# An encoder layer with a state-space scan: one direction's decay differences on GpSimd, and extra transposes on TensorE

### Which function is being tuned?

```
p = rms_norm(x) @ w_in                       # q, k, v, z, xbc, dt, memory queries
A = windowed_gqa(q, k, v, sink)              # |i - j| <= 128
B = ssd_bidirectional(z, xbc, dt)            # forward and backward chunked scans
C = memory_attention(mq, mk, mv)             # 4 heads into 256 memory tokens
x = x + concat(A, B, C) @ w_out
x = x + W_down(silu(g) * u),  [g, u] = conv3(rms_norm(x) @ w_ffn_up)
```

```
def segsum_exp(a):
    cs = cumsum(a, axis=-1)
    diff = cs[..., :, None] - cs[..., None, :]
    return exp(where(tril, diff, -inf))
...
    lmat = segsum_exp(a)
    cb = einsum('bclgn,bcsgn->bcgls', cf, bf)
    y_diag = einsum('bcgls,bcgels,bcsgep->bclgep', cb, lmat, xf)
```

### What does the change do?

In the scan the second direction's differences are taken by one GpSimd subtraction over 128x1024, and ScalarE rectifies them with one instruction in place of eight. TensorE gets 22 transposes per tile whose result nobody reads (4, 9 and 9 in three places of the tile), in a PSUM tile of its own. Behind the last transposes of the memory attention it gets 36 more, into a tile that is no longer read.

```diff
@@ memory, TensorE, at the end
             o_t(NT - 1)
+            pe.wait_ge(S["qcopy"], NT)
+            for _ in range(36):
+                T.transpose(q_ps[:, 0], ident[:, :], ident[:, :])
@@ ssm_forward
+        spare = b.ps("sf_spare", [P, P])
@@ TensorE
+            def fill(n):
+                for _ in range(n):
+                    T.transpose(spare[:, :], ident[:, :], ident[:, :])
...
                     m = T.transpose(m_ps[:, g], xc[:, s, (4 + g) * P:(5 + g) * P], ident[:, :])
                 m.then_inc(S["turn"], 1)
+                fill(4)
...
                 m.then_inc(S["off"], 1)
+                fill(9)
                 pe.wait_ge(S["bcopy"], t + 1)
...
                     turn_back(t - 2, s, before(t, 3))
+                fill(9)
@@ GpSimd
+            def difference(t, s):
+                pool.wait_ge(S["acs"], t + 1)
+                pool.wait_ge(rows_loaded[s], loaded_value(t, s))
+                if not before(t, 1):
+                    pool.wait_ge(S["m"], 2 * t)
+                g.tensor_tensor(drop[:, 1], bc(acs_t[:, s, NS:2 * NS].unsqueeze(2), [P, NS, P]), rows[:, s, 1],
+                                ALU.subtract).then_inc(S["sub"], 1)
             def body(t, s):
+                difference(t, s)
                 pool.wait_ge(S["xcopy"], t + 1)
@@ ScalarE
                     if d == 0:
                         act.wait_ge(rows_loaded[s], loaded_value(t, s))
-                    if not before(t, 1):
-                        act.wait_ge(S["m"], 2 * t - 1 + d)
-                    for h in range(NS):
-                        m = a.activation(drop[:, d, h], rows[:, s, d, h], ACT.Relu, scale=-1.0,
-                                         bias=acs_t[:, s, d * NS + h:d * NS + h + 1])
+                        if not before(t, 1):
+                            act.wait_ge(S["m"], 2 * t - 1)
+                        for h in range(NS):
+                            m = a.activation(drop[:, d, h], rows[:, s, d, h], ACT.Relu, scale=-1.0,
+                                             bias=acs_t[:, s, d * NS + h:d * NS + h + 1])
+                    else:
+                        act.wait_ge(S["sub"], t + 1)
+                        m = a.activation(drop[:, d], drop[:, d], ACT.Relu)
                     m.then_inc(S["drop"], 1)
```

### What did one profiled run look like?

One profiled execution on the slowest core, in us unless ns is written; L12 is line 12 of the kernel. 1 busy time (PEld: TensorE's weight loads), 2 busy tenths in 40 slices (PEclk: granted clock), 3 DMA queues, 4 the chain that ended last, 5 costly groups with the idle time before them and its releaser, 6 DMA issues. The chain is left out here.

```text
span 2051.4 us, 28235 instructions
## 1 busy us (share of the span) xinstructions
PE 1934.8 (94%) x10246; PEld 1661.2 (81%) x10246; DVE 1407.9 (69%) x1989; ACT 727.4 (35%) x1384; POOL 229.2 (11%) x250
## 2 busy tenths in 40 slices
PE   4999999999786999988899979999999999999998
PEld 3887888878686899977788868888888888888886
DVE  6664678545665788867232579788878888677975
ACT  5121122211674666744001343322322333254443
POOL 2000386430233001000000000000000000000000
PEclk7999999999767999989999989999999999999999
DMA  5433323323444111223521212222222222576453
GB/s 185 113 93 99 107 95 112 109 74 120 166 167 169 42 42 42 94 94 142 191 92 36 108 51 83 72 67 68 67 67 67 67 67 67 179 251 201 135 178 98
DMA packets 141609, 219.47 MB, mean 107 GB/s; under 512 B 11536, under 2 KB 77872, under 8 KB 140208
## 3 DMA queue, kind: packets, MB, share of 16 engines
q1 hardware_dynamic: 112240, 174.45, 26.4%
q10 hardware_dynamic: 29248, 43.41, 6.0%
HBM read 160.58 MB, written 57.24 MB: 106 GB/s over the span
## 5 line engine op out<-in xcount | busy, mean ns | idle before, releaser
L665 PE MATMUL pj_bank<-pj_whi,act_hi 128*128 128x512 f32 x400 | 159.6, 399 | 0.0
L665 PE MATMUL pj_bank<-pj_whi,act_lo 128*128 128x512 f32 x400 | 155.9, 390 | 0.0
L665 PE MATMUL pj_bank<-pj_wlo,act_hi 128*128 128x512 f32 x400 | 155.8, 389 | 0.0
L1103 ACT ACTIVATE at_pr<-at_sm,at_nm 128x385 f32<-128x385 f32 (+1 forms) x160 | 91.9, 575 | 71.6 <-DVE at_nm L1173 55.1
L1238 PEld LDWEIGHTS at_ops<-at_v,at_pt 128*128 128x128 f32 x832 | 112.2, 192 | 2.5 <-DVE at_pt L1156 2.0
L1238 PE MATMUL at_ops<-at_v,at_pt 128*128 128x64 f32 (+1 forms) x832 | 111.4, 266 | 1.0 <-DVE at_pt L1156 0.9
L1173 DVE CUSTOM_DVE_ANT_0 at_sm<-at_sps,at_mask,at_nsink 128x384 f32<-128x384 f32 (+1 forms) x160 | 90.0, 563 | 28.0 <-PE at_sps L1254 13.0
L2848 PE MATMUL fd_xps<-h_hi,ff_blo 128*128 128x256 f32 x352 | 99.6, 283 | 0.0
L2848 PE MATMUL fd_xps<-h_lo,ff_bhi 128*128 128x256 f32 x352 | 99.6, 283 | 0.0
L2848 PE MATMUL fd_xps<-h_hi,ff_bhi 128*128 128x256 f32 x352 | 99.4, 282 | 0.0
L665 PEld LDWEIGHTS pj_bank<-pj_whi,act_lo 128*128 128x128 f32 x400 | 75.1, 188 | 16.1
(11 more groups left out here) (356 smaller groups left out, 5526.6 us busy)
## 6 DMA issues: line engine op xcount, KB each, us to landing
fd_raw<-scratch_act SPq DMA_DIRECT2D x95, 256.0 KB, 2.9
ff_raw<-w_up SPq DMA_DIRECT2D x42, 512.0 KB, 4.7
pj_raw<-w_in SPq DMA_DIRECT2D x28, 512.0 KB, 3.8
scratch_act<-ff_gate SPq DMA_DIRECT2D x22, 640.5 KB, 3.2
sf_rows<-scratch_acs_rows SPq DMA_DIRECT2D x10, 1024.0 KB, 7.3
wo_raw<-w_out SPq DMA_DIRECT2D x16, 512.0 KB, 3.8
scratch_proj<-hd_pieces ACTq DMA_DIRECT2D x30, 256.0 KB, 2.0
fd_w<-w_down SPq DMA_DIRECT2D x15, 512.0 KB, 3.9
```

Of the source, the lines that this page charges most:

```text
L665: m = nc.tensor.matmul(out, left(a, k), right(c, k), start=(k == 0 and i == 0), stop=(k == KC - 1 and i == 2))
L1103: nc.scalar.activation(pr[:, h % 4, 0:w], sm[:, h, 0:w], ACT.Exp, bias=nm[:, s, h:h + 1], scale=-1.0, accum_out=rowsum[:, s, h:h + 1]).the ...
```

### What were the times without the change?

| | |
|---|---|
| time, median of 3 runs | 2047.41 us (2046.14 to 2049.0) |
| profiled execution | 2053.42 us, span 2051.4 us |
| TensorE, VectorE, ScalarE, GpSimd busy, share of the span | 94%, 69%, 35%, 11% |
| one rectifier of 128x128, x160 in the scan, median | 386 ns |
| one GpSimd product of 128x512, x20 in the scan, median | 1470 ns |
| granted TensorE clock, 536 to 548, 548 to 560, 560 to 572, 572 to 584 us | 0.50, 0.93, 0.50, 0.93 |
| granted TensorE clock, 980 to 985 and 985 to 990 us | 0.67, 1.00 |

### Faster or slower?

Run time went down by 0.76%.

The changed kernel takes 2032.41 us (median of 4 runs, 2032.11 to 2033.37) against 2048.2 us before: a ratio of 0.9924, 95% interval 0.991 to 0.9938, or 15.6 us less (12.7 to 18.4). The spread of the kernel before is wide: in 25 runs beside the experiments it took between 2039.07 and 2053.36 us.

A forecast was written before the change was run, and what follows sets the result against it. TensorE was taken to bound every second tile of the forward scan, at the low clock. Nine tiles saving 10.5 us and the output projection some 1 us made 11.5 us together, giving 2036 us, range 2028 to 2047 us.

The forecast's parts named there:

- the clock: Forward scan: with fillers TensorE has almost no idle time, so its clock, alternating between 0.50 and 0.93, is expected to stay up.
- GpSimd's part: Forward scan: GpSimd gains about 2.5 us in waiting time, ScalarE swaps 2.43 us for 1.0; loosens a fast tile slightly.
- The 36 transposes: Behind the memory attention: 4.7 us of fillers fit in a 6.39 us TensorE gap before the output projection, saving some 1 us.
- The sum of the tiles: Forward scan: tiles of 10.3 to 11.2 us instead of 12.1 on average; nine tiles save 8 to 16 us, likeliest 10.5.
- 7.2 us of TensorE's own work: Scan tile at full clock: about 7.2 us, half of what the slow tile's rows add up to; 10.1 us with fillers.
- The short tile of before: Forward scan before the change: a fast tile of 10.7 us or so, from a 13.5 us slow tile and a 24 us pair.
- The way to the other side: Scan: clock still falls every second tile, fillers cost 0.26 us each, five tiles grow some 3 us: 2062 us; chance of slower 0.09.

### Why was the prediction right, and where its sum was wrong?

The forecast was 2036 us with a range of 2028 to 2047 us; the kernel took 2032.41 us, 15.6 us less than before by the ratio. The mechanism in the loop, the clock, was forecast rightly. That the total came so near is in part luck: the sum had several terms wrong, and their errors went both ways.

Below, GpSimd's part means the second direction's differences on GpSimd with their one rectifier on ScalarE, and the fillers are the 22 transposes per tile of the scan. The 36 transposes are those behind the memory attention. With and without each of the three there are eight kernels, with one profile of each.

**Main cause.** The gain comes from the change in the forward scan: with the fillers and GpSimd's part, and without the 36 transposes behind the memory attention, the kernel took 2030.82 us, 17.2 us less than before. In the loop of the scan TensorE's granted clock no longer falls in every second tile. Before, loop tiles took 13.5 and 10.0 us in turn at clocks of about 0.50 and 0.93; now, from the loop's second step on, they take 9.6 to 9.9 us at 1.00. Over the five steps from tile 2 to tile 7 that is 50 us in place of 58 (two profiles of each). In the kernel before, TensorE waits 0.65 and 1.94 us at the end of a quick tile, and the next tile's products, from 585.76 us, take 6.93 us in place of 3.68:

```profile
575.34 3.68 PE L1662 MATMUL sf_gps<-sf_xdt,sf_mt 128*128 128x64 f32 x32
...
581.68 1.12 PE L1694 MATMUL sf_yps<-sf_state,hd_pieces 128*128 128x256 f32 x4 [0.65 <-DVE sf_state L1868]
...
584.74 1.22 PE L1700 MATMUL sf_mps<-hd_pieces 128*128 128x128 f32 x4 [1.94 <-ACT sf_btok L1780]
...
585.76 6.93 PE L1662 MATMUL sf_gps<-sf_xdt,sf_mt 128*128 128x64 f32 x32
```

In the changed kernel 4 and 9 of the fillers lie in these two places, and 0.33 us of waiting is left. Of the loop's 8 us the fillers alone give 6.4, and GpSimd's part on top of them 1.8. The rest of the gain lies at the ends of the scan and in later stages, and is only in part explained, as said below.

**The clock.** The prediction said that the fillers would leave TensorE almost no idle time and that its clock would then stay up. That held in the loop. With the fillers and no GpSimd part the loop stood at 1.00 in both profiles from 560 us on, and its five steps fell from 58.2 to 51.8 us (means of two). With GpSimd's part and no fillers TensorE still waited in the quick tile (0.56 and 1.72 us), and the clock went on falling, to 0.69 and 0.79 in the 12 us from 584 us, with long tiles of 11.6 to 13.1 us. The Trainium skill has a page, TensorE: Matmul & The Clock Gate, whose Part 1 says that the lower clock is the default and that activity releases it; these traces agree, as the loop that leaves TensorE the least idle (0.33 us in a tile of 9.84) is the one at 1.00. Outside the loop the clock did not stay up: the changed kernel's clock was 0.57 in the 12 us from 536 us, and behind the loop, where TensorE waits 4.41 us until VectorE has cleared the state for the second request group, 0.72 in the 12 us from 608 us.

```profile
610.23 1.11 PE L1692 MATMUL sf_xps<-hd_pieces 128*128 128x128 f32 x4 [4.41 <-DVE sf_state L1908]
```

**GpSimd's part was put at nothing, and is worth as much as the fillers.** The prediction said that it loosens a fast tile slightly and left it out of the sum. Alone it made the kernel 7.4 us faster, with the 36 transposes 6.1 us; the fillers alone gave 5.5 us, with the 36 transposes 5.3 us. In the loop at full clock the prediction's word fits: the five steps went from 51.8 to 50.0 us, under 0.4 us each. The rest lies elsewhere, and these are the rows on it:
- At full clock ScalarE is on the path of the longer tiles. With the fillers and eight rectifiers a pair of tiles took 10.4 and 9.7 us, and VectorE waited 0.36 us for an exponential that stood behind rectifiers and squares; with one rectifier the pair took 9.8 and 9.6 us.
- Without fillers, GpSimd's part shortens the long tiles too (11.6 to 13.1 us against 12.6 to 13.6). The clock was 0.69 to 0.79 in the stretches from 560 and 584 us, against 0.50 to 0.58; why it falls for less of the time was not tried.
- At the start of the scan the clock is low in seven of the eight profiles (0.50 to 0.61 in the 12 us from 536 us), and fillers alone cost time there: tiles 0 to 2 took 25.9 us with them, 23.6 without (means of two). With GpSimd's part as well they took 23.9 and 19.5 us.
- Behind the scan the length of unchanged code moves between executions (the memory attention took 81 to 87 us, as said below), so that part of the difference in the times may lie there. No run shows how much.

**The parts do not simply add, by the times; in the loop they overlap.** Undoing either half of the scan's change loses about 10 of the 15.6 us, more than half. In the traces of the scan the means of two profiles are 133.6 us with neither part, 128.0 with the fillers, 129.8 with GpSimd's part and 121.3 with both, so that 5.6 and 3.8 us alone become 12.3 us together. But this surplus of 3 us is not the loop's. There the parts alone save 6.4 and 3.6 us and both together 8.2, less than their sum; both shorten the same slow tiles. The surplus lies at the start (tiles 0 to 2: about 3 us more than the sum, most of it from the one profile of 19.5 us in which the clock was not low) and at the end. By the times the surplus is about 4 us, with intervals of several microseconds on each term. So neither its size nor a cause is shown.

**The sum of the tiles came out by two errors.** The prediction gave 10.3 to 11.2 us for a tile, from 7.2 us of TensorE's own work at full clock and 2.9 us of fillers, and took that for nine steps, 10.5 us saved. The four steps in the middle of the loop are shorter, 9.6 to 9.9 us. By its rows the tile's fillers add up to 2.9 us (1.15, 0.60 and 1.15), but rows of pipelined products overlap: from start to start the fillers take about 2.6 us, the own work about 6.9, and 0.33 us is idle. The prediction's 7.2 us were half of a sum of rows, which counts the overlapping ends twice. The short tile of before was also put at 10.7 us and was 10.0. The other five steps, outside the loop or at its start, took 8.6 to 13.0 us, mostly longer than forecast. Over all nine the mean of two profiles fell from 107.7 to 96.7 us, or 11.0 us saved, so that too long a loop tile and too short outer ones cancelled.

**From 11.0 to 15.6 us.** The whole scan fell by 12.3 us in the means of two profiles. What is left, some 3 us, lies behind it, and no experiment shows its cause; the memory attention is one place where it may lie.

**The 36 transposes.** The prediction put them at 1 us. In the traces they do what was meant: the output projection's first product takes 0.47 us in place of 0.77, and from the end of the memory attention to the feed-forward's first product took 243.7 to 243.9 us in the four profiles with them, 245.5 to 247.1 in the four without. But no gain can be measured at the end: alone they gave a ratio of 0.9988 (0.9966 to 1.001), and the feed-forward took 822.0 to 823.8 us in the profiles with them against 819.9 to 822.1 us without. Why it was longer there was not tried and stays open.

**What the profiles overstate.** The profiled spans differ by 21.1 us, 5.5 us more than the times do: the profiled execution of the kernel before took 2053.42 us, where its median is 2048.2. Of the 21.1 us, 4.7 lie in the memory attention, whose work was not changed up to its last transposes. It took 81.4 to 82.4 us in four of the eight profiles, 83.5 in one and 86.2 to 86.5 in three, and neither length goes with any one part of the change. The clock near its start tells them apart: in the 10 us from 890 us it was 1.00 in the four short ones, 0.78 in the one between and 0.50 to 0.57 in the three long ones. Both kernels with the whole scan change were short there; whether the earlier end of the scan sets that, and so feeds the extra gain of the two parts together, is open.

**The way to the other side** was that the clock still falls in every second tile and each filler then costs twice, which the prediction put at 15 us. At the start of the scan fillers at the lower clock did cost time: with the fillers alone two tiles took 12.6 and 13.1 us at a clock of 0.50, where the kernel before took 11.9 us for each. The loop was spared, so it cost some 2 us.

### What carries over to other kernels?

Where a trace shows tiles of the same work taking turns at 13.5 and 10 us, look at TensorE's granted clock before anything else: the engine's own short waits in the quick tile may be what slows the next one. Fillers in those waits can hold the clock, but first price the next limit at full clock (here ScalarE's rectifiers and the chain through VectorE), because removing it together with the fillers gave 16 us where each alone gave 5 to 7. About 8 of the 16 us are the loop's; the rest lies at the ends of the scan and behind it, where two executions of the same code differ by several microseconds. So judge such a change by several executions and by taking each part away, not by the difference of two traces.

### What did the runs show of the hardware that was not expected?

A GpSimd subtraction of 128x1024 beside VectorE's work lengthens one VectorE instruction whose two inputs both lie in SBUF. The product of the state with the decay of a whole chunk, by instruction (duration min, median, max in ns), in the changed kernel:

```profile
L1885 DVE TENSOR_TENSOR sf_scaled<-sf_state,ss_e_tot x10: 681/1122/1125, 528.2 to 627.7; 128x512 f32<-128x512 f32 x10
```

and with the fillers alone, where GpSimd has no subtraction:

```profile
L1869 DVE TENSOR_TENSOR sf_scaled<-sf_state,ss_e_tot x10: 678/680/1091, 528.4 to 630.5; 128x512 f32<-128x512 f32 x10
```

The median goes from 680 to 1122 ns, 0.44 us a tile (680 to 684 ns in the four profiles without the subtraction, 1121 to 1122 in the four with it), so GpSimd's part is not free even where GpSimd itself has time. The Trainium skill, GPSIMD Engine Reference, section 1, says that GpSimd's way to SBUF is shared with VectorE for instructions with two SBUF inputs; this trace agrees. Section 3.1 of that page gives about 2.6 cycles an element for an operation of two tensors, by which, at the 1.2 GHz that its section 1 gives for GpSimd, 1024 elements would be an estimated 2.2 us; the median of the subtraction here is 2.178 us.

The same code does not meet the same clock in every execution: the old scan took 136.4 and 130.7 us in two profiles, and the start of the scan with both parts 23.9 and 19.5 us, at a clock of 0.57 and 1.00 in the 12 us from 536 us. The times show it too: of ten runs with GpSimd's part alone the three of 2033 to 2036 us had a mean granted clock of 0.971 to 0.973, and six of the seven of 2041 to 2047 us had 0.961 to 0.967.
